# Experts stage of a streaming encoder layer: first rows gathered behind the barrier, a third fixed block and a third fixed expert loaded ahead of it

## The diff under test

The gather of the first rows moves from the end of the routing stage to the start of GpSimd's work in the experts stage. Expert 2 is fixed as lane A's third and the first block of expert 29 as lane B's third block, and the tables of constants that order the blocks follow. The 2 MB of expert 29's `gu` are issued behind the last store of rows, and the 3 MB of expert 2 behind the landing of that store, both ahead of the barrier; the loads behind it that they replace are gone.

```diff
-A_FIRST, A_SECOND, B_FIRST, B_SECOND = 0, 1, NE - 1, NE - 2
+A_FIRST, A_SECOND, A_THIRD, B_FIRST, B_SECOND, B_THIRD = 0, 1, 2, NE - 1, NE - 2, NE - 3
...
             sp.dma_start(k["h2"][t * P:t * P + r, :], h2[0:r, :]).then_inc(h2_stored, 16)
+        sp.dma_start(k["b_gu"][2][:, :, :], a["w_gu"][B_THIRD]).then_inc(b3_gu_ld, 16)
         sp.wait_ge(h2_stored, 16 * TILES)
+        sp.wait_ge(lgT_ready, TILES)
+        sp.dma_start(k["a_gu"][:, 2, :, :], a["w_gu"][A_THIRD]).then_inc(a3_ld, 16)
+        sp.dma_start(k["a_dn"][:, 2, :, :], a["w_dn"][A_THIRD]).then_inc(a3_ld, 16)
...
         pool.wait_ge(k["first_listed"], 16)
-        pool.wait_ge(x_zeroed, 3)
-        pool.wait_ge(h2_stored, 16 * TILES)
-        pool.indirect_dma_start(k["x"][0][:, :], None, k["h2"], bass.IndirectOffsetOnAxis(ap=route["entries"][:, 0, 0:1], axis=0),
-                                bounds_check=TOK - 1, oob_is_err=False).then_inc(k["first_gathered"], 16)
...
         landed(0)
-        sp.wait_ge(gu_ld[2], 16)
-        where(2, load)
...
+        gather(0)
         for p in (1, 2):
             listing(p)
...
-        held = expert(2)
-        act.wait_ge(gathered[0], 16)
-        load_gu(2, held)
         move_xT(0)
...
-            following(act, p + 2, n, lambda: load_dn(p + 2, expert(p + 2)))
+            following(act, p + 2, n, lambda: load_dn(p + 2, expert(p + 2) if p else B_THIRD))
...
-    last = np.arange(NE) >= B_SECOND
+    last = np.arange(NE) >= B_THIRD
...
-    c[BLOCK:P, K_FOLD + 1] += REGION * B_SECOND - BLOCK - DUMMY
+    for p, ex in enumerate((B_FIRST, B_SECOND, B_THIRD)):
+        c[BLOCK:P, K_FOLD + p] += REGION * ex - BLOCK - DUMMY
...
-    ends = np.isin(np.arange(NE), (A_FIRST, A_SECOND))
+    ends = np.isin(np.arange(NE), (A_FIRST, A_SECOND, A_THIRD))
```

More of the change, by code:

```diff
@@ L45 @@
 REGION = TOK + BLOCK
-ENTRIES = 2 * NE + 2
+ENTRIES = 2 * NE + 3
 DUMMY = NE * REGION
@@ L214, in build @@
             k["first_ld"] = [route.sem(f"first_ld_{n}") for n in ("a", "b_gu", "b_dn")]
+            k["third_ld"] = [route.sem(f"third_ld_{n}") for n in ("a", "b_gu")]
             k["second_ld"] = [route.sem(f"second_ld_{n}") for n in ("a", "b_gu", "b_dn")]
-            k["first_listed"], k["first_gathered"] = route.sem("first_listed"), route.sem("first_gathered")
+            k["first_listed"] = route.sem("first_listed")
             late = nc.sbuf_base
@@ L1508, in _ @@
         a2_ld, b2_gu_ld, b2_dn_ld = k["second_ld"]
+        a3_ld, b3_gu_ld = k["third_ld"]
         sp.dma_start(k["a_gu"][:, 0, :, :], a["w_gu"][A_FIRST]).then_inc(a_ld, 16)
@@ L1918, in experts @@
     listed = [k["first_listed"]] + [s.sem(f"listed{j}") for j in range(1, 4)]
-    gathered, scattered = [k["first_gathered"]] + [s.sem(f"gathered{j}") for j in (1, 2)], [s.sem(f"scattered{j}") for j in range(2)]
+    gathered, scattered = [s.sem(f"gathered{j}") for j in range(3)], [s.sem(f"scattered{j}") for j in range(2)]
     first_a, first_b_gu, first_b_dn = k["first_ld"]
     second_a, second_b_gu, second_b_dn = k["second_ld"]
-    gu_ld = [first_b_gu, second_b_gu, s.sem("gu_ld2")]
+    third_a, third_b_gu = k["third_ld"]
+    gu_ld = [first_b_gu, second_b_gu, third_b_gu]
     dn_ld = [first_b_dn, second_b_dn]
-    slot_ld = [first_a, second_a] + [s.sem(f"slot_ld{n}") for n in range(2, SLOTS)]
+    slot_ld = [first_a, second_a, third_a]
     own_dve, cols_done, table_ready, table_set = s.sem("own_dve"), s.sem("cols_done"), s.sem("table_ready"), s.sem("table_set")
```

## The computation

```python
g_idx = argmax(x @ w_rg + b_rg)                       # one of 4 groups for each row
e_val, e_idx = top_k(e_logits of that group, 2)       # two of its 8 experts
expert_id = g_idx * EXPERTS_PER_GROUP + e_idx         # 32 experts in all
def expert_step(acc, args):
    wg, wu, wd, cw = args                             # (1024, 256), (1024, 256), (256, 1024)
    hh = silu(x @ wg) * (x @ wu)
    return acc + (hh * cw[:, None]) @ wd, None
```

## The kernel as it stood

| | |
|---|---|
| median of 3 runs | 1183.55 us (1180.53 to 1185.81) |
| profiled execution | 1186.52 us, span 1184.7 us |
| PE busy | 1073.0 us (91%) |
| DVE, ACT, POOL busy | 479.5, 348.9, 403.2 us |
| DMA | 249.02 MB, mean 210 GB/s |

### One profiled run, no edit

The page is one execution under the profiler, slowest core; times in us unless marked ns, Lnnn a source line. Parts: engine busy times, 40 slices in busy tenths (PEclk is TensorE's granted clock), DMA queues, the critical chain, the costliest instruction groups (busy, mean ns, idle before and its releaser), DMA issues. The chain is left out here.

```text
span 1184.7 us, 20006 instructions
## 1 busy us (share of the span) xinstructions
PE 1073.0 (91%) x7010; PEld 738.8 (62%) x7010; DVE 479.5 (40%) x1287; ACT 348.9 (29%) x1117; POOL 403.2 (34%) x385
## 2 busy tenths in 40 slices
PE   5789999999999999999977999819999999999955
PEld 2468788988888888888765888513333333333322
DVE  0652344444444453545561577751121212112137
ACT  2751244434443343434452222211111111111112
POOL 1232434636461443434162354423222222221001
PEclk9889899999999999999998999958999999999978
DMA  9956453453444424141594222357899999999574
GB/s 373 408 197 194 110 141 100 105 141 98 119 120 121 106 63 122 30 123 42 153 290 173 85 72 72 150 220 281 326 410 387 415 412 398 403 380 409 191 300 169
DMA packets 157994, 249.02 MB, mean 210 GB/s; under 512 B 77544, under 2 KB 129336, under 8 KB 147136
## 3 DMA queue, kind: packets, MB, share of 16 engines
q1 hardware_dynamic: 139856, 145.74, 37.8%
q10 hardware_dynamic: 7056, 75.57, 15.8%
q0 software_dynamic: 10976, 26.32, 6.1%
HBM read 214.08 MB, written 42.94 MB: 217 GB/s over the span
## 5 line engine op out<-in xcount | busy, mean ns | idle before, releaser
L2081 PE MATMUL moe_gu_ps<-a_gu,moe_xT_sb 128*64 x416 | 189.3, 609 | 9.5 <-DMA b_gu<-in_w_gu 5.1
L2084 PE MATMUL moe_gu_ps<-b_gu,moe_xT_sb 128*64 128x512 f32 x416 | 189.3, 610 | 0.0
L1041 PE MATMUL att_piece_ps<-hT_hi,w_hi 128*128 128x384 f32 (+1 forms) x528 | 186.7, 354 | 2.3 <-DVE att_k_blocks_sb L1191 1.2
L1041 PE MATMUL att_piece_ps<-hT_hi,w_lo 128*128 128x384 f32 (+1 forms) x528 | 174.8, 331 | 0.0
L1041 PE MATMUL att_piece_ps<-hT_lo,w_hi 128*128 128x384 f32 (+1 forms) x528 | 174.4, 330 | 0.0
L1234 DVE COPY att_pT_sb<-att_pT_ps 128x512 f32<-128x512 f32 (+2 forms) x192 | 94.2, 518 | 133.3 <-PE att_pT_ps L1088 133.3
L2081 PEld LDWEIGHTS moe_gu_ps<-a_gu,moe_xT_sb 128*64 128x64 f32 x416 | 57.8, 140 | 133.6 <-issue 133.6
L1348 ACT ACTIVATE keep_rows_all_sb<-att_o_ps,att_rden_sb 128x64 f32<-128x64 f32 x144 | 37.2, 309 | 250.0 <-PE att_o_ps L1111 250.0
L1041 PEld LDWEIGHTS att_piece_ps<-hT_hi,w_hi 128*128 128x128 f32 x528 | 101.1, 191 | 14.3 <-issue 8.0
L1330 ACT ACTIVATE att_probs_sb<-att_probs_sb,att_nmax_sb 128x640 f32<-128x640 f32 (+5 forms) x144 | 100.9, 703 | 14.2 <-DVE att_nmax_sb L1220 13.1
L1041 PEld LDWEIGHTS att_piece_ps<-hT_lo,w_hi 128*128 128x128 f32 x528 | 100.8, 191 | 0.0
(11 more groups left out here) (315 smaller groups left out, 1919.7 us busy)
## 6 DMA issues: line engine op xcount, KB each, us to landing
b_gu<-in_w_gu ACTq DMA_DIRECT2D x24, 2048.0 KB, 17.7
b_dn<-in_w_dn ACTq DMA_DIRECT2D x24, 1024.0 KB, 11.2
keep_rows_all_sb<-in_w_ada SPq DMA_DIRECT2D x10, 2048.0 KB, 9.1
a_gu<-in_w_gu SPq DMA_DIRECT2D x10, 2048.0 KB, 13.3
att_w_raw_sb<-in_w_qkv SPq DMA_DIRECT2D x21, 512.0 KB, 3.6
a_dn<-in_w_dn SPq DMA_DIRECT2D x10, 1024.0 KB, 20.3
w_out_parts<-keep_rows_all_sb SPq DMA_DIRECT2D x16, 512.0 KB, 4.5
in_w_ada_sb<-in_w_ada SPq DMA_DIRECT2D x2, 2048.0 KB, 19.6
```

Of the source, the lines that this page charges most:

```text
L1041: ins = pe.matmul(bank[:, 0:hi - lo], w[:, kind, kc, :], x[:, kc, lo:hi], start=(m == 0), stop=(m == 3 * NC - 1))
L2081: pe.matmul(gu_ps[p % 2][LANE[0], :], xT[:, c, LANE[0]], a_gu[:, bass.ds(slot, 1), c, :].rearrange("p a n -> p (a n)"), start=(c == 0), st ...
L2084: ins = pe.matmul(gu_ps[p % 2][LANE[1], :], xT[:, c, LANE[1]], b_gu[p % 3][:, c, :], start=(c == 0), stop=(c == NC - 1))
```

## Expected

It took small operations at the barrier, then TensorE, as the limit. Earlier loads bought almost nothing and barrier terms summed to minus 1 to plus 2 us, nearest zero, giving 1183 us, from 1176 to 1192.

## On the chip

The edit cost 0.89% of the run time.

The changed kernel took 1194.49 us (1191.04 to 1198.56, 6 runs), the kernel before 1184.68 (1180.53 to 1186.23, 6 runs): a ratio of 1.0089, interval 1.0064 to 1.0113. It is slower by over 0.5%. The profiled execution took 1193.78 us, span 1192.0.

A forecast was written before the change was run, and what follows sets the result against it.

The forecast's parts named there:

- Five megabytes loaded earlier buy almost nothing: Loads ahead of the barrier: 5 MB earlier, about 12 us at 406 GB/s, should buy almost nothing.
- The barrier comes forward by the gather's issue: At the barrier: taking the gather's issue away brings it 1.0 us forward, perhaps more if it waits for the gather.
- the first list lands up to 3.1 us later under load: GpSimd's first list ahead of the barrier: fetched under the new loads, it costs up to 3.1 us more.
- the first rows come perhaps 1 us late: Behind the barrier: first rows gathered beside VectorE's table work, perhaps 1 us later than TensorE wants them.
- The sum: Barrier terms together, gather's issue against later list and first rows: minus 1 to plus 2 us, nearest to zero.
- the strongest rival: Lane A's fourth expert, if expert 2 has one block: TensorE stalls 4 to 8 us, near 1191; slower had 0.25.

## Looking back

### Why the prediction was wrong

I forecast 1183 us and, most likely, no change; it became slower by 0.89% (0.64 to 1.13%), and 1194.49 us lies above the range of 1176 to 1192.

**The main cause is the order of experts that the change fixes, and not where the loads are issued.** Lane A, one of the two streams of blocks, holds the weights of three experts at a time, each in a slot that is loaded anew when its expert is through. Expert 2 has one block of rows, and putting it third takes the place of expert 3, which has four. The weights of the fourth expert can go out only when the first slot comes free (850 us in the trace), and TensorE wanted them 13.5 us later (its first matmul with them started at 871.23, after 7.5 us of waiting). The last of them, the down weights, landed 20.06 us after their issue, with DMA busy for 0.97 of that time, the other lane's loads among it. Gate and up, which the first matmuls read, had landed after 13.4 us, at 863.6, just when TensorE came; but the kernel lets it begin only when both have landed. So most of the stall is a wait for weights that the step reads later; no run let TensorE begin with gate and up alone. TensorE stood 7.5 us, and then ran its next matmuls 0.84 us apart in place of 0.42 (from 871.2 to 874.8 the granted clock was 0.50, the lower of its two levels), so that the step took 21.3 us and not 11.7. Putting the four-block expert 3 third, with all else of the change kept, brought the step back to 11.69 us and the time from 1.0089 to 1.0028 of the kernel before (1.0003 to 1.0053); forcing expert 2 third in the kernel before and changing nothing else stalled the step to 21.22 us and gave 1.0038 (1.0014 to 1.0062), 1190.75 us against 1183.86. What is left with expert 3 third, 3.3 us by its ratio, belongs to the loads and the gather.

Point by point:

- *Five megabytes loaded earlier buy almost nothing, since the transfers drain before DMA is full, and later loads go out as steps free buffers.* The outcome is right, and in the changed kernel the loads had landed by 794.5 us, well ahead of the stretch in which DMA is full. With expert 3 third, loading them ahead of the barrier gave no gain: 1188.18 us with them ahead, 1185.99 with them behind, and the kernel before at 1183.86. But that is in part luck, a balance of two costs: ahead of the barrier they made the barrier 6.4 us later, behind it they made TensorE wait 6.1 us for the first rows, and the first step came 20.3 and 20.1 us behind VectorE's last work ahead of the barrier (17.8 in the kernel before).
- *The barrier comes forward by the gather's issue, 1.0 us, and perhaps more if it waits for the gather; against it, the first list lands up to 3.1 us later under load, and the first rows come perhaps 1 us late; in sum minus 1 to plus 2 us.* The sum was too small at its upper end: its own terms give up to plus 3.1 (less 1.0, plus 3.1, plus 1), and one was left out. Counted from VectorE's last work on its columns ahead of the barrier (a cast) to its first operation behind it, the kernel before took 10.3 us, the changed one 12.9, and the changed one with expert 3 third and its loads moved behind the barrier 6.3. So the gather's move was worth about 4 us, not 1: the barrier did wait for the gather. GpSimd's DRAIN at the barrier took 5.19 us in the kernel before, with the gather under way, and 1.60 in the changed one. The loads took 6.4 us (12.69 less 6.27) with expert 3 third in both: 3.3 for the scatters of the lists, which land ahead of the first list (6.62 us waited in place of 3.28), and 3.1 for the list itself (7.19 in place of 4.10). The second was in the sum; the first, as large, was the term that I did not put there. The first rows' gather, which I feared by 1 us, made TensorE wait nothing in the changed kernel, and 6.1 us where the loads were behind the barrier.
- *If expert 2 has only one block, the fourth expert is wanted a step after its load, which takes 15 us beside the other lane's 3 MB; TensorE stalls 4 to 8 us, near 1191 us.* This is the step that failed, and by its weight: the mechanism is the one that happened and the stall was 7.5 us, but I made it the less likely case, in a chance of 0.25 for slower, and put it at nothing in the sum. Nothing had to be guessed: the counts follow from the reference's routing on its fixed inputs (18 rows of expert 2, 51 of expert 1, 211 of expert 3, in blocks of 64). With them the strongest rival was the forecast. Its price was worked out too low as well. The load took 20 us and not 15: at the 386 GB/s measured in that time some 8.0 MB were moved, by my estimate, and not 6. And 15 us less one step of 11.7 would give a stall of 3.3 us, so that the range of 4 to 8 held in spite of its sum. What I left out was the slow clock behind the wait, some 2 us (21.3 less 11.7 less 7.5).

The Trainium skill, "DMA: Bandwidth & Descriptors", section "Queues, rings and completion order", says that each DMA engine takes turns between the queues that have work for it, a packet at a time. The trace agrees in kind: in the changed kernel the last small scatter of the lists, issued at 779.42, landed 7.0 us later, ahead of the 2 MB load that had been issued at 765.55 and landed 21.5 us later. The Trainium skill, "DMA: Bandwidth & Descriptors", section "Anatomy of one DMA — SWDGE (gpsimd) path", gives about 2.0 us of fixed time for a DMA that GpSimd issues. In the kernel before the first list landed 2.4 us after its issue began, with DMA nearly idle (a share of 0.11 from 785.3 to 795.6); beside the loads, in the changed kernel, it took 5.4 us, so that no fixed figure held under load.

What stays open: in the times the parts do not add up exactly. Forcing the order alone measures 4.5 us by its ratio and 6.9 by the medians, where its profile shows one step 9.5 us longer; the loads and the gather, with expert 3 third, measure 3.3 us by the ratio. Together the ratios give 7.8 against 10.5 (0.0089 of 1184.68), and the intervals, some 3 us to either side, cover the difference. In the profiles, counted from VectorE's cast to the last step, the change costs 11.6 us and its halves 6.1 and 2.2. Most of that gap is one thing counted twice: the profiled execution of the kernel before lost some 2.8 us to a low clock early in the stage, which none of the others did.

Behind the stalled step, from step 6 to 25, the kernel before needed 229.9 us, forcing the order alone 229.6, the changed kernel 231.9, the one with expert 3 third 232.5, and that one with its loads behind the barrier 231.0. So in these single profiles the loads and the gather cost 1 to 3 us more there, far from the barrier. In the changed kernel TensorE waited up to 3.0 us for VectorE there, which itself waited for a scatter of output rows that took 26.81 us:

```profile
1048.41 26.81 DMA expert_rows<-y,route_entries_sb
```

With expert 3 third this wait was 2.9 us; in the other three kernels it was at most 1.0. Why that scatter held TensorE up only with the loads ahead of the barrier was not tried.

### What to carry to other kernels

Prefetching by name fixes an order, and the order is part of the change: count how long each fixed item lasts, and ask whether the load that follows it is issued early enough, here 20 us ahead under the other lane's traffic. A slot that turns over after one step hides far less than one that lasts four. Ask too which part of a load the first instructions read, and whether they wait for more than that, as here for the down weights. And when idle DMA time ahead of a barrier is filled, list what small transfers the barrier itself waits for, for each of them now lands among the large ones.

### What the runs showed that was not expected

A barrier behind an indirect gather came about 4.2 us after the gather's issue had ended (791.38 to 795.63); with no gather outstanding and DMA idle it came 3.4 us after the end of the list's issue (789.56 to 792.96), the landing of the list included. What held it is an instruction of GpSimd's queue at the barrier, DRAIN, here in the kernel before and in the changed one (durations in ns, then the start in us):

```profile
L231 POOLq DRAIN  x1: 5187/5187/5187, 790.2 to 790.2; - x1
...
L232 POOLq DRAIN  x1: 1602/1602/1602, 792.8 to 792.8; - x1
```

In the kernel before the gather landed 4.1 us after its issue at 790.38, and VectorE went on 1.1 us behind that. The kernel with the order alone changed shows the same: a DRAIN of 5.16 us, a gather that landed 4.1 us after 792.40, and VectorE 1.1 us behind it. In the three kernels without a gather ahead of the barrier the DRAIN took 1.60 us, and VectorE went on 2.0 to 2.1 us behind the landing of the list. All five traces agree that the barrier waits until the gather has landed; no run tried it with nothing else changed.

The first gather of 128 rows, issued beside 5 MB of loads, took 11.06 us in the chain of that run, and TensorE waited 6.1 us of it.
